# A fused attention, gMLP and retrieval layer on one core: three input tiles load separately, behind pieces 20, 22 and 24, and are squared beside pieces 28 to 30

## The chip, the core and the metric

One core of a Trainium2 chip. The metric is the device time of one execution in microseconds; the profile's times are from one profiled execution of the same program.

## The reference

One layer of an encoder, float32, 512 positions of 2048 channels:

```
h = rms_norm(x)
q, k, v, u_g, v_g = split(h @ w_in)                  # 2048 -> 5120
y_sb = stick_breaking_attention(norm(q), norm(k), v) # 8 heads of 128, blocks of 128 positions
y_sg = chunked_spatial_gating(gelu(u_g), gelu(v_g))  # gMLP, blocks of 128 positions
x = x + concat(rms_norm(y_sb), rms_norm(y_sg)) @ w_out
x = x + peer_ffn(rms_norm(x))                        # 16 of 16384 experts per head and position
```

In the attention `z = q k^T / sqrt(128)`, `log_sigmoid(-z)` is summed from the right over the earlier positions, and the weight is `exp(log_sigmoid(z) + sum)`.

## The kernel before, in words

**Tiles and order.** The 512 positions are 4 tiles of 128. Tile 0, called A, runs ahead of tiles 1 to 3, called B, so that its retrieval of experts can run on the other engines beside B's projections. The order is: A's input projection, B's first quarter of it, A's output projection, A's query, the rest of B, and the experts. Every engine's order is written out by hand in its own block (SyncE from L424, GpSimd from L558, ScalarE from L656, VectorE from L1063, TensorE from L1605); the engines meet through semaphores only.

**Pieces.** The weights stream as pieces of 128x2048 float32 (1 MB). A's input projection is pieces 0 to 39, in ten groups of four (a group i is 512 output columns: q, q, k, k, v, v, gate, gate, u, u). Of each piece ScalarE makes a rounded copy, hi (`hi_upto`, L660), and VectorE the rest, lo (`lo_upto`, L1067), which takes the place of the raw piece. TensorE (`piece_a`, L1625) then makes 12 matmuls of 128x512. Pieces 0 to 35 rotate over six places, and SyncE's `load_upto` (L428) issues piece n when TensorE has freed the place (piece n - 6) and ScalarE has made hi of piece n - 4:

```
if before >= 0:
    sp_eng.wait_ge(freed[SLOT[before]], USE[before])
if n < IN_B0 and USE[n] > 1:
    sp_eng.wait_ge(hi_ok[SLOT[n]], USE[n] - 1)
```

**ScalarE** (L742) goes group by group: hi of the pieces up to 4i + 5, then the evacuation of group i (`evac_a`, L696, with the squares of the heads), then what belongs to the attention: after group 5 the turned q and k (qTA, kT0), after 6 the softplus parts of z (sptA: Abs, Exp, Ln), after 7 the root of the gate's statistics and the weights' Exp, after 8 the result.

**VectorE** (L1118 to L1169) makes lo pieces, with other work between them at written places: the norms of q and k, the squares of x0B (L1138, `junk_x` takes the products), the softplus sum and its mask (spA, L1151 and L1154), the block mask on z (L1157), the gate's norm. **TensorE** (L1675) adds after group 5 the turning of q and k, after 6 z, after 7 the tail sums from spA (L1702), after 8 the attention's product and the turning of x0B into bT.

**x0B** holds tiles 1 to 3 of the input (3 MB). It is loaded behind piece 17 (L469), squared beside pieces 20 to 22, and read by TensorE from L1712 on, with the diagonals that VectorE makes from its inverse norms (L1149). **The gMLP parameters** sgwA and sgnA (0.5 MB each, L472 and L473) are loaded when the squares are made, between pieces 27 and 28; VectorE reads them from L1159 on. In memory junk_x lay at 120 KB, where sgwA and gA come later; qA and kA lie at 180 and 184 KB.

The wait of group i's evacuation is for its fourth piece:

```
wait_piece(act, IN_A + 4 * i + 3)
```

Of the kernel before, what the change touches and what calls it, by code (L numbers as in the profile page):

```python
# [5 lines left out]
ALU = mybir.AluOpType  # L6
ACT = mybir.ActivationFunctionType
AX_X = mybir.AxisListType.X
F32 = mybir.dt.float32
# [3 lines left out]
P = 128  # L13
SEQ = 512
D = 2048
KD = D // P
HEADS = 8
# [19 lines left out]
TB = NB // P  # L37
# [129 lines left out]
def layer(nc, x, nm, nf, ny, qn, kn, sgn, sgw, sgb, keys, w_in, w_out, w_q, pu, u_rows, pv, v_rows, nf_row, out):  # L167
# [6 lines left out]
    def at(name, shape, dt, kb):  # L174
        return nc.alloc_sbuf_tensor_at(name, shape, dt, offset=16512 + int(kb * 1024))
# [7 lines left out]
    def place(n):  # L183
        return PLACE[n]
# [4 lines left out]
    aT_lo = at("aT_lo", [P, KD, P], F32R, 140)  # L189

    junk_in = at("junk_in", [P, D], F32, 48)
    junk_x = at("junk_x", [P, D], F32, 120)
    qTA = at("qTA", [P, HEADS, P], F32, 48)
    sptA = at("sptA", [P, HEADS, P], F32, 52)
    spA = at("spA", [P, HEADS, P], F32, 56)
    x0B = at("x0B", [P, TB, D], F32, 96)
# [66 lines left out]
    keep = at("keep", [P, P], F32, 193.5)  # L263
    block_m = at("block_m", [P, P], F32, 194)
# [39 lines left out]
    with ExitStack() as ctx:  # L304
# [6 lines left out]
        s_xa, s_xb, s_sgp = sem("x_a_loaded"), sem("x_b_loaded"), sem("gmlp_loaded")  # L311
# [15 lines left out]
        qk_a, qkT_a, qkT_a_out = sem("qk_a_normed"), sem("qk_a_turned"), sem("qk_a_copied")  # L327
# [67 lines left out]
        def bcast(ap, shape, *axes):  # L395
            for a in axes:
                ap = ap.unsqueeze(a)
            return ap.broadcast_to(shape)
# [26 lines left out]
        def _(sp_eng):  # L425
            cursor = [0]

            def load_upto(last):  # L428
                while cursor[0] <= min(last, N_PIECES - 1):
                    n = cursor[0]  # L430
                    cursor[0] += 1
                    before = PREV_AT[n]
# [5 lines that stand above are left out]
                    if n < IN_B0:  # L438
                        src = w_in[4 * IN_ORDER[n // 4] + n % 4]
                    elif n < OUT_A:  # L440
                        src = w_in[n - IN_B0]
                    elif n < IN_B1:
                        src = w_out[n - OUT_A]
                    elif n < QUERY_A:
                        src = w_in[4 + n - IN_B1]
                    elif n < IN_B2:
                        src = w_q[n - QUERY_A]
                    elif n < OUT_B:
                        m = n - IN_B2 + 6
                        src = w_in[4 * IN_ORDER[m // 4] + m % 4]  # L450
                    elif n < QUERY_B:
                        src = w_out[n - OUT_B]
                    elif n < AHEAD:
                        src = w_q[n - QUERY_B]
                    elif n < DOWN:
                        src = pu[n - AHEAD]
                    elif n < BOTH:
                        src = pv[n - DOWN]
                    elif n < LAST:
                        m = (n - BOTH) // 2  # L460
                        src = pv[V_BOTH + m] if (n - BOTH) % 2 else pu[PRE + m]
                    else:
                        src = pv[NK - GROUP + n - LAST]
                    sp_eng.dma_start(ring_raw[place(n)][:], src).then_inc(full[SLOT[n]], 16)

            by_tile = x.rearrange("(t p) d -> p t d", p=P)
            sp_eng.dma_start(xA[:], x[0:P, :]).then_inc(s_xa, 16)
            load_upto(17)
            sp_eng.dma_start(x0B[:], by_tile[:, 1:4, :]).then_inc(s_xb, 16)  # L469
            load_upto(27)  # L470
            sp_eng.wait_ge(row_sq[IN_NORM_B], TB)
            sp_eng.dma_start(sgwA[:], sgw).then_inc(s_sgp, 16)  # L472
            sp_eng.dma_start(sgnA[:], sgn).then_inc(s_sgp, 16)  # L473
# [183 lines left out]
        def _(act):  # L657
# [9 lines left out]
            def root(stage, n):  # L667
                act.wait_ge(var_made, stage + 1)
                act.activation(ss_of(stage, n), ss_of(stage, n), ACT.Sqrt).then_inc(rooted, 1)
# [72 lines left out]
            for i in range(10):  # L742
                if i < 9:
                    hi_upto(4 * i + 5)
                    evac_a(i)
                if i == 3:
                    act.wait_ge(st_var, 1)
                    act.activation(statA[:, 0:2, :], statA[:, 0:2, :], ACT.Sqrt).then_inc(st_root, 1)
                elif i == 5:
                    act.wait_ge(qkT_a, 8)  # L750
                    act.activation(qTA[:], ps[:, 4:6, :].rearrange("p b (h n) -> p (b h) n", h=4), ACT.Copy, scale=qgain)\
                       .then_inc(qkT_a_out, 1)
                    act.wait_ge(qkT_a, 16)
                    act.activation(kT0[:], ps[:, 6:8, :].rearrange("p b (h n) -> p (b h) n", h=4), ACT.Copy, scale=kgain)\
                       .then_inc(qkT_a_out, 1)
                    root(IN_NORM_B, TB)
                elif i == 6:
                    zA = ps[:, 2:4, :].rearrange("p b (h n) -> p (b h) n", h=4)
                    act.wait_ge(z_a, 1)
                    act.activation(sptA[:], zA, ACT.Abs).then_inc(z_a_ln, 1)  # L760
                    act.wait_ge(z_a_ln, 1)
                    act.activation(sptA[:], sptA[:], ACT.Exp, scale=-1.0).then_inc(z_a_ln, 1)
                    act.wait_ge(z_a_ln, 2)
                    act.activation(sptA[:], sptA[:], ACT.Ln, bias=1.0).then_inc(z_a_ln, 1)
                elif i == 7:
                    act.wait_ge(st_var, 2)
                    act.activation(statA[:, 2, :], statA[:, 2, :], ACT.Sqrt).then_inc(st_root, 1)
                    act.wait_ge(zb_a, 1)
                    act.activation(sptA[:], zA, ACT.Exp).then_inc(w_a, 1)
                elif i == 8:  # L770
                    act.wait_ge(pv_a, 1)
                    act.activation(qA[:], ps[:, 5:7, :].rearrange("p b n -> p (b n)"), ACT.Copy).then_inc(y_a, 1)
                    act.wait_ge(y_a, 1)
                    act.activation(junkA[:], qA[:], ACT.Square, accum_out=ss_of(MIX_NORM_A, 2)[:, 0:1])\
                       .then_inc(row_sq[MIX_NORM_A], 1)
                    turn_hi_b(IN_NORM_B, 0, 8)
                    hi_upto(39)
                    turn_hi_b(IN_NORM_B, 8, KD)
                    hi_upto(41)
# [284 lines left out]
        def _(dve):  # L1064
            cursor = [0]

            def lo_upto(last):  # L1067
                while cursor[0] <= last:
                    n = cursor[0]
                    cursor[0] += 1  # L1070
                    if lo_on_pool(n):
                        continue
                    s = place(n)
                    dve.wait_ge(hi_ok[SLOT[n]], USE[n])
                    dve.tensor_tensor(ring_lo[s][:], ring_raw[s][:], ring_hi[s][:].bitcast(F32), ALU.subtract)\  # L1075
                       .then_inc(lo_ok[SLOT[n]], 1)
# [50 lines left out]
            for j, src in ((0, qA), (1, kA)):  # L1127
                heads = src[:].rearrange("p (h c) -> p h c", h=HEADS)
                dve.tensor_tensor(heads, heads, bcast(statA[:, j, :], [P, HEADS, HD], 2), ALU.mult).then_inc(qk_a, 1)
            zA = ps[:, 2:4, :].rearrange("p b (h n) -> p (b h) n", h=4)  # L1130

            dve.wait_ge(s_xb, 16)
            for t in range(TB):
                lo_upto(20 + t)
                if t:
                    dve.wait_ge(row_sq[IN_NORM_B], t)
                x_t = x0B[:, t, :]
                dve.tensor_tensor_reduce(out=junk_x[:], in0=x_t, in1=x_t, scale=1.0, scalar=0.0, op0=ALU.mult,  # L1138
                                         op1=ALU.add, accum_out=ss_of(IN_NORM_B, TB)[:, t:t + 1])\
                   .then_inc(row_sq[IN_NORM_B], 1)  # L1140
            dve.wait_ge(row_sq[IN_NORM_B], TB)
            dve.tensor_scalar(ss_of(IN_NORM_B, TB), ss_of(IN_NORM_B, TB), 1.0 / D, EPS, ALU.mult, ALU.add)\
               .then_inc(var_made, 1)
            lo_upto(29)
            dve.wait_ge(rooted, IN_NORM_B + 1)
            dve.reciprocal(ss_of(IN_NORM_B, TB), ss_of(IN_NORM_B, TB)).then_inc(inverted, 1)
            dve.wait_ge(inverted, IN_NORM_B + 1)
            dve.wait_ge(turned[IN_NORM_A], KD)
            diagonals(IN_NORM_B, TB)  # L1149
            dve.wait_ge(z_a_ln, 3)  # L1150
            dve.scalar_tensor_tensor(out=spA[:], in0=zA, scalar=0.0, in1=sptA[:], op0=ALU.max, op1=ALU.add)\  # L1151
               .then_inc(sp_a, 1)
            dve.wait_ge(sp_a, 1)
            dve.tensor_tensor(spA[:], spA[:], bcast(keep[:], [P, HEADS, P], 1), ALU.mult).then_inc(sp_a, 1)  # L1154
            lo_upto(33)
            dve.wait_ge(tails_a, 1)
            dve.tensor_tensor(zA, zA, bcast(block_m[:], [P, HEADS, P], 1), ALU.add).then_inc(zb_a, 1)  # L1157
            invert_stats(statA[:, 2, :], SQ_A[7])
            dve.wait_ge(s_sgp, 32)  # L1159
            dve.memset(sgwA[64:128, :, 0:64], 0.0).then_inc(s_sgm, 1)  # L1160
# [945 lines left out]
```

## Time and profile before

| what | us |
|---|---|
| median of three runs | 3003.98 |
| lowest and highest run | 3002.12, 3006.79 |
| the profiled execution, its own time | 3010.59 |
| its span in the trace | 3008.9 |

The span runs from the first to the last instruction of the trace; the time has 1.7 us more around it. TensorE's busy time is a model of its pipelined matmuls. "hi" appears in the rows as ring_hi, "lo" as ring_lo, raw pieces as ring_raw. In a timeline a row can merge several instructions of one kind (xN).

### The profile page before, as it was taken

The numbers are of one execution on the slowest core, as the hardware profiler recorded it, in microseconds if no ns is written. First come the engines' busy times: TensorE is split into PE (matmuls) and PEld (weight loads), VectorE is DVE, ScalarE is ACT, GpSimd is POOL, SyncE is SP. The second block draws the span as 40 slices with busy tenths as digits, with TensorE's granted clock in tenths as the row PEclk, the third lists the DMA queues.
The fourth block names the chain that finished last, engine by engine and source line by source line (L and its number), as shares of the span: only waits on it lengthen the run. The fifth ranks groups of instructions, "written<-read, shape, count | busy, mean of one in ns | idle before, by whom it ended". The sixth has DMA issues, their size and how long they took to land.

```text
span 3008.9 us, 43140 instructions
## 1 busy us (share of the span) xinstructions
PE 2873.1 (95%) x17781; PEld 2716.2 (90%) x17781; DVE 2236.0 (74%) x3112; ACT 1187.2 (39%) x1390; POOL 1531.7 (51%) x628
## 2 busy tenths in 40 slices
PE   7899999978989989999899999999999999999998
PEld 6677788856869989999899899999999999999998
DVE  6756577776777789998786577777677777777886
ACT  7755532457233333333333333333333333333331
POOL 0000163321333468872333578788766776766662
PEclk9999999999999999999999999999999999999999
DMA  9637538854796866666788899999999999999996
GB/s 372 258 142 286 215 129 346 331 219 179 302 349 263 321 225 232 235 217 239 295 310 330 321 363 363 358 366 354 360 351 368 397 359 380 363 371 375 347 364 218
DMA packets 183932, 915.75 MB, mean 304 GB/s; under 512 B 16944, under 2 KB 76448, under 8 KB 78272
## 3 DMA queue, kind: packets, MB, share of 16 engines
q1 hardware_dynamic: 115888, 485.79, 43.1%
q0 software_dynamic: 56112, 406.05, 35.5%
q10 hardware_dynamic: 11808, 22.29, 1.9%
q8 instruction: 74, 1.21, 0.2%
q14 instruction: 50, 0.41, 0.0%
HBM read 872.31 MB, written 41.68 MB: 304 GB/s over the span
## 4 chain that ended last, share of the span: by engine, by line
PE 67%; DVE 17%; DMA 8%; ACT 5%; issue 2%; POOL 1%; SPq 0%; DVEq 0%; ACTq 0%
PE ps L1647 11%; PE ps L1995 9%; PE ps L1997 9%; PE ps L1996 9%; PE ps L1927 5%; PE ps L1928 5%; PE ps L1926 5%; PE ps L1911 4%; DVE ring_lo L1075 4%; PE ps L1634 3%; DMA ring_raw<-peer_u 2%; DMA rows<-peer_u_rows,idx_far 2%; DVE rows L1302 2%; PE ps L1969 2%; ACT ring_hi L665 2%
## 5 line engine op out<-in xcount | busy, mean ns | idle before, releaser
L590 POOL TENSOR_TENSOR ring_lo<-ring_raw,ring_hi 128x2048 fp32r<-128x2048 f32 x215 | 1035.2, 4815 | 715.7 <-ACT ring_hi L665 712.8
L665 ACT ACTIVATE ring_hi<-ring_raw 128x2048 fp32r<-128x2048 f32 x400 | 761.4, 1916 | 622.0 <-DMA ring_raw<-peer_u 203.9
L1926 PE MATMUL ps<-bT_hi,ring_hi 128*128 128x320 f32 x2048 | 642.5, 314 | 5.7 <-DVE ring_lo L1075 3.2
L1995 PE MATMUL ps<-a_hi,ring_hi 128*128 128x320 f32 x2048 | 634.7, 310 | 10.9 <-DVE a_lo L1486 4.2
L1927 PE MATMUL ps<-bT_lo,ring_hi 128*128 128x320 f32 x2048 | 635.4, 310 | 0.0
L1928 PE MATMUL ps<-bT_hi,ring_lo 128*128 128x320 f32 x2048 | 635.1, 310 | 0.0
L1996 PE MATMUL ps<-a_lo,ring_hi 128*128 128x320 f32 x2048 | 632.9, 309 | 0.0
L1997 PE MATMUL ps<-a_hi,ring_lo 128*128 128x320 f32 x2048 | 632.8, 309 | 0.0
L1075 DVE TENSOR_TENSOR ring_lo<-ring_raw,ring_hi 128x2048 fp32r<-128x2048 f32 x185 | 446.8, 2431 | 218.6 <-ACT ring_hi L665 218.3
L618 POOL DMA_INDIRECT rows<-peer_u_rows,idx_far x128 | 228.0, 1781 | 446.0 <-DVE z_far L1302 405.5
L1995 PEld LDWEIGHTS ps<-a_hi,ring_hi 128*128 128x128 f32 x2048 | 384.4, 188 | 17.2 <-issue 9.8
L1926 PEld LDWEIGHTS ps<-bT_hi,ring_hi 128*128 128x128 f32 x2048 | 387.4, 189 | 6.2 <-issue 6.1
L1927 PEld LDWEIGHTS ps<-bT_lo,ring_hi 128*128 128x128 f32 x2048 | 387.2, 189 | 0.0
L1928 PEld LDWEIGHTS ps<-bT_hi,ring_lo 128*128 128x128 f32 x2048 | 386.6, 189 | 0.0
L1996 PEld LDWEIGHTS ps<-a_lo,ring_hi 128*128 128x128 f32 x2048 | 384.5, 188 | 0.0
L1997 PEld LDWEIGHTS ps<-a_hi,ring_lo 128*128 128x128 f32 x2048 | 384.4, 188 | 0.0
L1302 DVE CUSTOM_DVE_ANT_0 rows<-rows,h_far 128x2048 f32<-128x2048 f32 x128 | 324.0, 2546 | 59.5 <-DMA rows<-peer_u_rows,idx_far 58.7
L1540 DVE TENSOR_TENSOR yT<-ps,yT 128x320 f32<-128x320 f32 x496 | 232.2, 485 | 167.4 <-PE ps L1997 159.9
L1312 DVE SCALAR_TENSOR_TENSOR ps<-rows,a_far,ps 128x2048 f32<-128x2048 f32 x127 | 298.2, 2348 | 14.9 <-DMA rows<-peer_v_rows,idx_far 13.0
L618 POOL DMA_INDIRECT rows<-peer_v_rows,idx_far x128 | 136.7, 1068 | 170.2 <-DVE ps L1312 111.6
L1647 PE MATMUL ps<-ring_hi,bT_hi 128*128 128x512 f32 x660 | 187.2, 392 | 10.7 <-DVE ring_lo L1075 10.0
L1647 PE MATMUL ps<-ring_lo,bT_hi 128*128 128x512 f32 x660 | 186.1, 390 | 0.0
(297 smaller groups left out, 3697.0 us busy)
## 6 DMA issues: line engine op xcount, KB each, us to landing
ring_raw<-peer_u SPq DMA_DIRECT2D x128, 1024.0 KB
ring_raw<-peer_v SPq DMA_DIRECT2D x128, 1024.0 KB
ring_raw<-w_in SPq DMA_DIRECT2D x80, 1024.0 KB
ring_raw<-w_out SPq DMA_DIRECT2D x32, 1024.0 KB
ring_raw<-w_query SPq DMA_DIRECT2D x32, 1024.0 KB
g_pair<-gates_scratch SPq DMA_DIRECT2D x64, 320.0 KB
gelu_scratch<-ahead ACTq DMA_DIRECT2D x72, 160.0 KB
g_in<-gelu_scratch SPq DMA_DIRECT2D x72, 160.0 KB
```

Of the source, the lines that this page charges most:

```text
L590: pool.tensor_tensor(ring_lo[s][:], ring_raw[s][:], ring_hi[s][:].bitcast(F32), ALU.subtract)\
L618: pool.indirect_dma_start(out=dst[:], out_offset=None, in_=u_rows if kind == "u" else v_rows, in_offset=bass.IndirectOffsetOnAxis(ap=idx_f ...
L665: act.activation(ring_hi[place(n)][:], ring_raw[place(n)][:], ACT.Copy).then_inc(hi_ok[SLOT[n]], 1)
L1075: dve.tensor_tensor(ring_lo[s][:], ring_raw[s][:], ring_hi[s][:].bitcast(F32), ALU.subtract)\
L1302: dve.tensor_tensor_reduce(out=src, in0=src, in1=h_far[:] if kind == "u" else acc, scale=1.0, scalar=0.0, op0=ALU.mult, op1=ALU.add, accum ...
L1647: last = pe.matmul(ps[:, bank + t, :], w[:, k, t * P:(t + 1) * P], m[s][:, cols], start=first, stop=end)
L1926: pe.matmul(dst, hi[:, e], bT_hi[:, k, 0:NEAR], start=(k == 0), stop=False)
L1927: pe.matmul(dst, hi[:, e], bT_lo[:, k, 0:NEAR], start=False, stop=False)
L1928: last = pe.matmul(dst, lo[:, e], bT_hi[:, k, 0:NEAR], start=False, stop=(k == KD - 1))
L1995: pe.matmul(dst, hi[:, col], a_hi[:, par, e, :], start=(e == 0), stop=False)
L1996: pe.matmul(dst, hi[:, col], a_lo[:, par, e, :], start=False, stop=False)
L1997: last = pe.matmul(dst, lo[:, col], a_hi[:, par, e, :], start=False, stop=(e == GROUP - 1))
```

## The change

The one load of x0B becomes three, one for each tile, behind pieces 20, 22 and 24; the second and the third wait until the one before has landed. The gMLP parameters are issued behind piece 32 instead of 27, still after a wait for the squares. On VectorE the softplus sum and its mask come behind lo 27; then come lo 28, square of tile 1, lo 29, square of tile 2, lo 30, square of tile 3, lo 31 to 33, the block mask, and only then the inverse norms and the diagonals. On ScalarE the root of the norms moves from the end of group 5 to group 7, behind its evacuation. junk_x moves to 180 KB, on the place of qA and kA, so the squares wait until TensorE has turned both.

```diff
--- before.py
+++ after.py
@@ -189,7 +189,7 @@
     aT_lo = at("aT_lo", [P, KD, P], F32R, 140)
 
     junk_in = at("junk_in", [P, D], F32, 48)
-    junk_x = at("junk_x", [P, D], F32, 120)
+    junk_x = at("junk_x", [P, D], F32, 180)
     qTA = at("qTA", [P, HEADS, P], F32, 48)
     sptA = at("sptA", [P, HEADS, P], F32, 52)
     spA = at("spA", [P, HEADS, P], F32, 56)
@@ -465,9 +465,12 @@
 
             by_tile = x.rearrange("(t p) d -> p t d", p=P)
             sp_eng.dma_start(xA[:], x[0:P, :]).then_inc(s_xa, 16)
-            load_upto(17)
-            sp_eng.dma_start(x0B[:], by_tile[:, 1:4, :]).then_inc(s_xb, 16)
-            load_upto(27)
+            for t in range(TB):
+                load_upto(20 + 2 * t)
+                if t:
+                    sp_eng.wait_ge(s_xb, 16 * t)
+                sp_eng.dma_start(x0B[:, t, :], by_tile[:, t + 1, :]).then_inc(s_xb, 16)
+            load_upto(32)
             sp_eng.wait_ge(row_sq[IN_NORM_B], TB)
             sp_eng.dma_start(sgwA[:], sgw).then_inc(s_sgp, 16)
             sp_eng.dma_start(sgnA[:], sgn).then_inc(s_sgp, 16)
@@ -753,7 +756,6 @@
                     act.wait_ge(qkT_a, 16)
                     act.activation(kT0[:], ps[:, 6:8, :].rearrange("p b (h n) -> p (b h) n", h=4), ACT.Copy, scale=kgain)\
                        .then_inc(qkT_a_out, 1)
-                    root(IN_NORM_B, TB)
                 elif i == 6:
                     zA = ps[:, 2:4, :].rearrange("p b (h n) -> p (b h) n", h=4)
                     act.wait_ge(z_a, 1)
@@ -763,6 +765,7 @@
                     act.wait_ge(z_a_ln, 2)
                     act.activation(sptA[:], sptA[:], ACT.Ln, bias=1.0).then_inc(z_a_ln, 1)
                 elif i == 7:
+                    root(IN_NORM_B, TB)
                     act.wait_ge(st_var, 2)
                     act.activation(statA[:, 2, :], statA[:, 2, :], ACT.Sqrt).then_inc(st_root, 1)
                     act.wait_ge(zb_a, 1)
@@ -1128,10 +1131,17 @@
                 heads = src[:].rearrange("p (h c) -> p h c", h=HEADS)
                 dve.tensor_tensor(heads, heads, bcast(statA[:, j, :], [P, HEADS, HD], 2), ALU.mult).then_inc(qk_a, 1)
             zA = ps[:, 2:4, :].rearrange("p b (h n) -> p (b h) n", h=4)
-
-            dve.wait_ge(s_xb, 16)
+            lo_upto(27)
+            dve.wait_ge(z_a_ln, 3)
+            dve.scalar_tensor_tensor(out=spA[:], in0=zA, scalar=0.0, in1=sptA[:], op0=ALU.max, op1=ALU.add)\
+               .then_inc(sp_a, 1)
+            dve.wait_ge(sp_a, 1)
+            dve.tensor_tensor(spA[:], spA[:], bcast(keep[:], [P, HEADS, P], 1), ALU.mult).then_inc(sp_a, 1)
+
+            dve.wait_ge(qkT_a, 16)
             for t in range(TB):
-                lo_upto(20 + t)
+                lo_upto(28 + t)
+                dve.wait_ge(s_xb, 16 * (t + 1))
                 if t:
                     dve.wait_ge(row_sq[IN_NORM_B], t)
                 x_t = x0B[:, t, :]
@@ -1141,20 +1151,14 @@
             dve.wait_ge(row_sq[IN_NORM_B], TB)
             dve.tensor_scalar(ss_of(IN_NORM_B, TB), ss_of(IN_NORM_B, TB), 1.0 / D, EPS, ALU.mult, ALU.add)\
                .then_inc(var_made, 1)
-            lo_upto(29)
+            lo_upto(33)
+            dve.wait_ge(tails_a, 1)
+            dve.tensor_tensor(zA, zA, bcast(block_m[:], [P, HEADS, P], 1), ALU.add).then_inc(zb_a, 1)
             dve.wait_ge(rooted, IN_NORM_B + 1)
             dve.reciprocal(ss_of(IN_NORM_B, TB), ss_of(IN_NORM_B, TB)).then_inc(inverted, 1)
             dve.wait_ge(inverted, IN_NORM_B + 1)
             dve.wait_ge(turned[IN_NORM_A], KD)
             diagonals(IN_NORM_B, TB)
-            dve.wait_ge(z_a_ln, 3)
-            dve.scalar_tensor_tensor(out=spA[:], in0=zA, scalar=0.0, in1=sptA[:], op0=ALU.max, op1=ALU.add)\
-               .then_inc(sp_a, 1)
-            dve.wait_ge(sp_a, 1)
-            dve.tensor_tensor(spA[:], spA[:], bcast(keep[:], [P, HEADS, P], 1), ALU.mult).then_inc(sp_a, 1)
-            lo_upto(33)
-            dve.wait_ge(tails_a, 1)
-            dve.tensor_tensor(zA, zA, bcast(block_m[:], [P, HEADS, P], 1), ALU.add).then_inc(zb_a, 1)
             invert_stats(statA[:, 2, :], SQ_A[7])
             dve.wait_ge(s_sgp, 32)
             dve.memset(sgwA[64:128, :, 0:64], 0.0).then_inc(s_sgm, 1)
```

## Rows read from the trace of the kernel before

**Rows 1.** The page: its head and the line of TensorE in its first section.

```profile
span 3008.9 us, 43140 instructions
...
PE 2873.1 (95%) x17781; PEld 2716.2 (90%) x17781; DVE 2236.0 (74%) x3112; ACT 1187.2 (39%) x1390; POOL 1531.7 (51%) x628
```

**Rows 2.** Windows: length; busy PE, PEld, DVE, ACT, POOL (count); PEclk, DMA share, GB/s.

```profile
60.00:80.00 20.00, 15.58 (x62) 12.40 (x61) 15.75 (x10) 10.47 (x15) 0.00 (x0) 0.91 1.00 408
...
120.00:145.00 25.00, 22.08 (x76) 16.85 (x77) 19.77 (x20) 18.01 (x21) 0.00 (x0) 0.84 0.62 232
145.00:215.00 70.00, 67.46 (x378) 58.40 (x376) 35.05 (x52) 39.38 (x77) 0.00 (x0) 1.00 0.37 136
```

**Rows 3.** Chain of waits, 55 to 250 us: start us, us, what.

```profile
57.69 3.07 PE ps L1634 x12
...
60.78 13.12 DMA ring_raw<-w_in
...
91.65 3.04 PE ps L1634 x12
...
102.00 5.79 PE ps L1634 x24
...
120.14 7.83 PE ps L1634 x24
...
137.94 7.36 PE ps L1634 x24
```

**Rows 4.** Timeline of DVE: start us, us, engine, line, operation, tiles, count [idle before].

```profile
67.05 1.22 DVE L1129 TENSOR_TENSOR kA<-kA,small 128x1024 f32<-128x1024 f32 x1
...
78.08 2.28 DVE L1138 CUSTOM_DVE_ANT_0 junk_x<-x0B 128x2048 f32<-128x2048 f32 x1
...
80.29 2.29 DVE L1075 TENSOR_TENSOR ring_lo<-ring_raw,ring_hi 128x2048 fp32r<-128x2048 f32 x1
...
86.91 2.28 DVE L1138 CUSTOM_DVE_ANT_0 junk_x<-x0B 128x2048 f32<-128x2048 f32 x1
...
108.67 0.68 DVE L1088 TENSOR_SCALAR diag<-ident,small 128x128 f32<-128x128 f32 x3
...
117.80 8.89 DVE L1075 TENSOR_TENSOR ring_lo<-ring_raw,ring_hi 128x2048 fp32r<-128x2048 f32 x4
```

**Rows 5.** DMA issues up to 250 us: tiles, queue, count, KB, median us to landing.

```profile
xA<-x SPq DMA_DIRECT2D x1, 1024.0 KB, 4.9
sgwA<-sg_w SPq DMA_DIRECT2D x1, 512.0 KB, 4.1
sgnA<-sg_norm SPq DMA_DIRECT2D x1, 512.0 KB, 6.6
```

**Rows 6.** Timeline of ACT, 68 to 134 us.

```profile
68.97 1.91 ACT L665 ACTIVATE ring_hi<-ring_raw 128x2048 fp32r<-128x2048 f32 x1 [3.38 <-DMA ring_raw<-w_in]
...
76.46 1.92 ACT L665 ACTIVATE ring_hi<-ring_raw 128x2048 fp32r<-128x2048 f32 x1 [0.63 <-DMA ring_raw<-w_in]
...
94.73 0.60 ACT L701 ACTIVATE vA<-ps 128x512 f32<-128x512 f32 x1 [5.63 <-PE ps L1634]
...
96.61 1.11 ACT L754 ACTIVATE kT<-ps,small 128x1024 f32<-128x1024 f32 x1
...
114.31 1.06 ACT L764 ACTIVATE sptA<-sptA 128x1024 f32<-128x1024 f32 x1
...
127.99 0.60 ACT L701 ACTIVATE gA<-ps 128x512 f32<-128x512 f32 x1 [4.12 <-PE ps L1634]
...
129.91 1.28 ACT L767 ACT_TABLE_LOAD   x1
...
132.73 1.03 ACT L769 ACTIVATE sptA<-ps 128x1024 f32<-128x1024 f32 x1
```

**Rows 7.** Timeline of SP's queue: the transfer into sgwA, and piece 33.

```profile
89.23 0.33 SPq L472 DMA_DIRECT2D sgwA<-sg_w  x1
...
107.80 0.33 SPq L464 DMA_DIRECT2D ring_raw<-w_in  x1
```

## The prediction

> The profiled execution took 3010.59 us for a span of 3008.9 [rows 1], 6.6 us above the median of the three runs shown (3003.98). All sums are differences of this one trace and are then added to the median. About 0.2% (6.0 us) is what a measurement of this kernel can tell from no change.
>
> **What bounds the kernel now.** I read the page first: TensorE is busy 95% of the span [rows 1], so the question is what a late start costs it. Then the windows: between 145 and 215 us TensorE is busy 67.46 of 70 us [rows 2]. That stretch follows the edited code and can give back at most 2.5 us; what the first 145 us lose or win is carried to the end. Then the chain of waits for the first 150 us: it shows where TensorE stands still. Pieces are the 1 MB blocks of the weights; "hi" is ScalarE's rounding of one, "lo" VectorE's rest. The difference between 24 and 12 matmuls (5.79 and 3.07) is one piece on TensorE, 2.72 us [rows 3]. TensorE stops in four places:
> - behind piece 17, where the chain is a transfer of 13.12 us: the 3 MB of x0B stand in front of the pieces [rows 3]. In this stretch the DMA share is 1.00 [rows 2].
> - before piece 23, until 91.65 [rows 3]: VectorE makes squares between its lo pieces, and a pair takes 4.4 us (three squares start at 78.08 to 86.91) against 2.72 of a piece on TensorE [rows 4].
> - from the end of 29 to 120.14, behind softplus; pieces 30 and 31 then take 7.83 us, not 5.79.
> - before 34, until 137.94 [rows 3].
> In the last two a part of the time runs at the lower of the clock's two levels (1.2 of 2.4 GHz): the window 120 to 145 has a mean grant of 0.84 [rows 2], after TensorE had stood.
>
> **Part 1: transfers by tile, up to the end of piece 27 (now 107.79, [rows 3]).** Piece 14 ends at 60.76, so 17 ends at 68.9 in both kernels. Unqueued, 1 MB lands 4.9 us after its issue (xA) [rows 5]; queued, they land 2.5 us apart (four hi pieces, each started by its landing, from 68.97 to 76.46) [rows 6]. Without x0B ahead, 18 to 20 land by 65.6 (60.78 + 4.8) and VectorE is the limit: it ends kA at 68.3, makes lo 18 by 70.5, and TensorE starts 18 at 70.6 [rows 4]. It runs 18 to 23 without a gap (lo pieces come every 2.2 us: four in 8.89): 70.6 + 6 x 2.72 = 86.9.
> The queue behind piece 20 is now: tile 1, 21, 22, tile 2, 23, 24, tile 3, 25: eight transfers of 2.5, so 25 lands at 65.6 + 20 = 85.6. SP's new waits (tile 2 for tile 1, tile 3 for tile 2) hold pieces 23 to 25 behind them, but tile 1 lands at 68.1, tile 2 at 75.6, and other pieces are in flight each time, so I cost them at nothing; the cover is that standing queue. Without it each costs the unqueued part, 4.9 - 2.5 = 2.4 us.
> ScalarE ends hi 25 at 87.5, then does evacuation, qTA and kT0 (94.73 to 97.72 now, of which 0.3 a wait) to 90.2, hi 26 to 92.1; lo 26 is there at 94.4 [rows 6]. TensorE has ended 25 by then (since 86.9 it had transposes and two pieces, 5.4), so 26 and 27 end at **99.9**. Gain: **7.9 us**. Lower bound 6.5 (some landings 1 to 1.5 later); upper 9.5, if TensorE ran on without any stop but the 11.6 us per four pieces.
>
> The Trainium skill bears here ("DMA: Bandwidth & Descriptors", Anatomy of one DMA, and Rules for kernel authors): a DMA costs a fixed 2.0 us beside its bytes, and small transfers are to be coalesced. By it, an estimate, two of three tiles that wait for the one before would cost 4 us more than one transfer of 3 MB. The trace agrees on the single transfer and bears against the sum, since queued landings are 2.5 apart.
>
> **Part 2: from the end of 27, called X, to piece 33.** Now lo 28 and 29 are made ahead of softplus; in the change VectorE waits for softplus first. ScalarE's side is unchanged: the last step ends at 115.37 = X + 7.6, the two spA operations take 2.4 (lo 30 starts at 117.80) [rows 4], [rows 6]. So lo 28 runs from X + 10.0 to X + 12.3, and TensorE, which had pieces 28 and 29 for this time, stands. Then come square, lo 29, square, lo 30, square, lo 31, lo 32: lo 29 at 16.8, lo 30 at 21.2, the last square at 23.4, lo 31 at 25.7, lo 32 at 27.9 (all after X).
> On SP's queue the load of piece 33, now issued at X (107.80) [rows 7], stands behind the two parameter transfers, and these behind the third square: issue at X + 23.4. What is late next is piece 33. Bounds for its landing: 2 MB alone in the queue, 2 x 2.5 + 2.4 = 7.4; or as now, where sgnA is in 0.3 + 6.6 = 6.9 behind the issue of sgwA [rows 5], [rows 7] and one piece follows at 2.5: 9.4, with a piece ahead of all. I take 8.6, nearer the second, as the same two transfers are in it: X + 32.0. Queued behind it are 34 to 36 (they land 2.5 apart, no more in the way). Hi 33 takes 1.9 to X + 33.9, lo 33 2.3 to 36.25.
>
> **Part 3: piece 33 to piece 34.** ScalarE's code has hi 33 ahead of the evacuation of group 7, so this too starts at X + 33.9: Gelu's table 1.28, evacuation and squares 1.9 (127.99 to 129.90), Sqrt's table 1.28, the moved root 0.2: X + 38.6 [rows 6]. The root shares that table with the next one, so moving it adds no table; leaving group 5 it saves 0.1. VectorE answers with reciprocal (0.2), three diagonals (0.7) and the variance (0.2), now ahead of the second root and so on the path: 1.1. Then root 0.2, Exp's table 1.28, Exp 1.0: X + 42.3. Hi 34 1.9, lo 34 2.3: TensorE starts 34 at **X + 46.5**. Now it starts at 137.94 = X + 30.15 [rows 3]. Loss: **16.3 us**, of which 9.7 would be there even with 33 in time: then lo 33 comes at X + 30.1, the evacuation waits for 31 (X + 28.5), and the same steps from there start 34 at X + 39.9; the late load adds 6.6.
> That the squares leave pieces 20 to 23, junk_x on qA's and kA's place (VectorE's wait for the transposes is met by then) and the block mask (beside ScalarE) cost nothing; the cover is VectorE's and ScalarE's idle time.
> Clock: TensorE stands from X + 39 to X + 46.5. Now 34 and 35 take 7.36 behind 2.8 us of standing, 30 and 31 7.83 behind 5.1 [rows 3]. Pieces 28 to 32 can run slow without harm (3 us of slack before 33). For 34 and 35 I take + 0.5, between 0 and 3.5 (all of both at half the clock, 2 x 5.44 = 10.9).
>
> **Sum:** - 7.9 + 16.3 + 0.5 = + 8.9. Span 3017.8; against the median **3012.9 us**.
>
> **Rivals.**
> 1. The tiles' waits drain the queue. Two times 2.4 us on landings 23 to 25, all before hi 25, which has no slack behind it: + 4.8, so 3017.7. Against it stands a DMA share of 1.00. Chance 0.07. The rule of the Trainium skill cited above is of this kind.
> 2. Not slower: the late piece 33 is absorbed. Place: ScalarE's wait at hi 33. It decides by whether 33 lands by X + 25.9, when lo 33 would still be in time. For it: TensorE's own work after X (six pieces, the score and tail products) is only some 20 us of the 46, so the critical steps are short ones, of which I may have put some in line that overlap. Price: only the 9.7 of the order on VectorE is lost, + 1.8, 3005.8; with the clock's losses of now (7.83 and 7.36 against 5.79, together 3.6) gone as well, - 1.8, 3002.2. Against: the order on SP, and 23.4 + 7.4 is over 25.9. Chance 0.15, most of it within 0.2%, 0.04 faster.
> 3. The gain of part 1 is smaller and more of the clock is lost: gain 6.5, clock 3.5, landing 9.4, so 16.3 + 0.8 + 3.5 - 6.5 = + 14.1, 3018.1. Chance 0.1.
> Forecast, with the sum between + 5 and + 12: 0.68.
>
> **Numbers.** The range goes from 3005.0 (rival 2's upper part) to 3018.5 (rival 3 and 1). Slower by over 0.2% (over + 6.0): forecast's part above 6, 0.6, and rivals 1 and 3: 0.77. Within: 0.19. Faster: 0.04.
>
> **What would show it.** In the changed profile: no transfer of 3 MB into x0B; piece 27's end near 100; TensorE without work from about 102 to 112; SP's issue of sgwA near 123.3; a gap on ScalarE of some 19 us ended by the load of w_in near 132; piece 34 starting near 146.4 instead of 137.94, and everything behind it shifted by the same 8 to 9 us. Wrong would be: ScalarE not waiting for piece 33, or a shift at 34 that is gone at 215.

## The result and the profile after

Four runs of the changed kernel take 3018.94 us in the median (3016.39 to 3024.26), four of the kernel before 3003.78. The ratio is 1.0043, interval 1.0025 to 1.0062: slower by some 13 us. In twelve more runs of the same kernel (e10 below) it is 1.0035, interval 1.0019 to 1.0051. The forecast was + 8.9 us, 3012.9, in a range of 3005.0 to 3018.5. The median stands 0.4 us above that range, the time that the ratio gives on 3003.98 (3016.9) within it; the direction is as forecast.

The chain of waits of the changed kernel, up to 250 us, answers to [rows 3] ("..." marks rows left out; L1638 is L1634 of before, L668 L665, L1078 L1075, L1148 L1138):

```profile
18.64 11.21 PE ps L1638 x48
...
58.87 3.05 PE ps L1638 x12
...
62.31 10.01 DMA x0B<-x
...
72.33 7.45 DMA x0B<-x
...
80.21 9.48 DMA ring_raw<-w_in
...
98.31 5.79 PE ps L1638 x24
...
114.10 2.29 DVE ring_lo L1078
...
125.13 2.29 DVE junk_x L1148
...
127.45 0.33 SPq L475
127.78 0.05 issue
127.83 0.43 SPq L476
...
128.36 7.61 DMA ring_raw<-w_in
...
150.40 7.49 PE ps L1638 x24
```

Piece 27 ends at 104.10 (98.31 + 5.79), 3.7 us earlier than before. Behind it the chain goes through lo 28, the squares, the parameters' issue on SyncE and the transfer of piece 33; piece 34 starts at 150.40, against 137.94 in [rows 3]: 12.5 us late. The first 48 matmuls, pieces 0 to 3, tell how much of this is the execution's own. In the same view of the kernel before they stand as:

```profile
17.44 11.24 PE ps L1634 x48
```

Piece 3 ends at 28.7 and at 29.85 us. No edit acts there, so 1.2 us are taken off: the change costs **11.3 us at piece 34**. In the tables below all is therefore counted from the end of piece 3, and X is the end of piece 27.

ScalarE's timeline from 74 us on answers to [rows 6]; its first four rows are the landings of pieces 21, 23, 24 and 25, used further below:

```profile
74.82 1.92 ACT L668 ACTIVATE ring_hi<-ring_raw 128x2048 fp32r<-128x2048 f32 x1 [2.67 <-DMA ring_raw<-w_in]
...
82.27 1.92 ACT L668 ACTIVATE ring_hi<-ring_raw 128x2048 fp32r<-128x2048 f32 x1 [2.41 <-DMA ring_raw<-w_in]
84.76 1.91 ACT L668 ACTIVATE ring_hi<-ring_raw 128x2048 fp32r<-128x2048 f32 x1 [0.57 <-DMA ring_raw<-w_in]
89.72 1.91 ACT L668 ACTIVATE ring_hi<-ring_raw 128x2048 fp32r<-128x2048 f32 x1 [3.04 <-DMA ring_raw<-w_in]
...
111.58 5.50 ACT L668 ACTIVATE ring_hi<-ring_raw 128x2048 fp32r<-128x2048 f32 x3
135.99 1.91 ACT L668 ACTIVATE ring_hi<-ring_raw 128x2048 fp32r<-128x2048 f32 x1 [18.92 <-DMA ring_raw<-w_in]
137.92 1.28 ACT L704 ACT_TABLE_LOAD   x1
139.21 0.60 ACT L704 ACTIVATE gA<-ps 128x512 f32<-128x512 f32 x1
141.14 1.28 ACT L672 ACT_TABLE_LOAD   x1
142.43 0.21 ACT L672 ACTIVATE small<-small 128x3 f32<-128x3 f32 x1
...
145.20 1.02 ACT L772 ACTIVATE sptA<-ps 128x1024 f32<-128x1024 f32 x1
```

The wait of 18.92 us is the one forecast (some 19 us). What stands behind it (evacuation, two roots, the weights' Exp, hi 34 at 146.12) had its inputs earlier and waits only for its turn in the queue. Windows (columns as in [rows 2]; the first two are used in the last section):

```profile
0.00:60.00 60.00, 46.01 (x205) 37.96 (x206) 39.47 (x36) 44.43 (x66) 6.52 (x21) 1.00 0.91 342
62.00:95.00 33.00, 30.39 (x140) 24.52 (x139) 24.28 (x14) 20.69 (x23) 0.00 (x0) 1.00 1.00 416
...
100.00:120.00 20.00, 9.33 (x42) 7.76 (x42) 8.72 (x7) 15.89 (x19) 0.00 (x0) 0.74 0.30 116
120.00:145.00 25.00, 19.05 (x69) 13.46 (x67) 17.25 (x19) 7.87 (x15) 0.00 (x0) 0.93 0.63 252
145.00:155.00 10.00, 4.60 (x13) 3.65 (x14) 8.95 (x12) 9.69 (x7) 0.00 (x0) 0.66 0.49 178
155.00:225.00 70.00, 68.89 (x385) 59.92 (x384) 36.99 (x53) 36.78 (x67) 0.00 (x0) 1.00 0.35 127
```

TensorE works 9.33 of 20 us between 100 and 120 with a mean grant of 0.74, and the 70 us behind 155 hold no room to give anything back.

**How the shift travels.** The first load of an expert matrix for the way down (`ring_raw<-peer_v`) is issued at 1655.7 us before and at 1668.4 after: 12.7 later. From there on single executions differ. The spans are 3008.9 and 3014.7, only 5.8 apart, while the profiled execution of e10 has its first such load at 1670.7 and a span of 3022.3. One execution thus tells the local shift to some 1.5 us (11.3 here, 12.7 in e10, both at piece 34), and the total only within several us; the ratios come from the runs.

### The profile page after: what moved, and what is told of

Read it like the earlier page. It is cut to its first block, busy times and chain, and to the rows that moved or that the text cites. A ratio compares the mean times of both kernels' runs of the same rounds, so it can differ in the third digit from the quotient of the medians.

```text
span 3014.7 us, 43144 instructions
## 1 busy us (share of the span) xinstructions
PE 2870.0 (95%) x17781; PEld 2713.4 (90%) x17781; DVE 2212.5 (73%) x3112; ACT 1187.3 (39%) x1390; POOL 1528.4 (51%) x628
## 4 chain that ended last, share of the span: by engine, by line
PE 67%; DVE 16%; DMA 9%; ACT 5%; issue 2%; POOL 1%; SPq 0%; ACTq 0%; DVEq 0%
PE ps L1651 10%; PE ps L1999 10%; PE ps L2000 10%; PE ps L2001 10%; PE ps L1931 5%; PE ps L1932 5%; PE ps L1930 5%; PE ps L1915 4%; PE ps L1638 3%; DVE ring_lo L1078 3%; DVE rows L1306 3%; DMA rows<-peer_u_rows,idx_far 2%; DMA ring_raw<-peer_u 2%; ACT ring_hi L668 2%; PE ps L1973 2%
## 5 line engine op out<-in xcount | busy, mean ns | idle before, releaser
L668 ACT ACTIVATE ring_hi<-ring_raw 128x2048 fp32r<-128x2048 f32 x400 | 762.2, 1917 | 691.0 <-DMA ring_raw<-peer_u 225.4
L1078 DVE TENSOR_TENSOR ring_lo<-ring_raw,ring_hi 128x2048 fp32r<-128x2048 f32 x185 | 429.7, 2337 | 229.8 <-ACT ring_hi L668 229.8
L621 POOL DMA_INDIRECT rows<-peer_u_rows,idx_far x128 | 221.5, 1730 | 452.8 <-DVE z_far L1306 414.4
L1999 PEld LDWEIGHTS ps<-a_hi,ring_hi 128*128 128x128 f32 x2048 | 384.4, 188 | 12.3 <-issue 8.8
L1651 PE MATMUL ps<-ring_hi,bT_hi 128*128 128x512 f32 x660 | 188.6, 394 | 13.1 <-DVE ring_lo L1078 12.3
```

The lines of the kernel that those rows point to most:

```text
L621: pool.indirect_dma_start(out=dst[:], out_offset=None, in_=u_rows if kind == "u" else v_rows, in_offset=bass.IndirectOffsetOnAxis(ap=idx_f ...
L668: act.activation(ring_hi[place(n)][:], ring_raw[place(n)][:], ACT.Copy).then_inc(hi_ok[SLOT[n]], 1)
L1651: last = pe.matmul(ps[:, bank + t, :], w[:, k, t * P:(t + 1) * P], m[s][:, cols], start=first, stop=end)
L1999: pe.matmul(dst, hi[:, col], a_hi[:, par, e, :], start=(e == 0), stop=False)
```

## The experiments

The theory after the first comparison: the loss sits in two steps behind X, VectorE's order (softplus ahead of lo 28 and 29) and, on top of it, the load of piece 33 behind the squares; the gain ahead of X is limited by transfers. The rivals are in the expectations. The times in the table are from one profile of each kernel; the ratios are from the timed runs, each against runs of the kernel before made beside it:

| kernel | end of piece 3 | X | X from piece 3 | 34 starts | 34 from X | ratio to before (95%) |
|---|---|---|---|---|---|---|
| before | 28.7 | 107.8 | 79.1 | 137.9 | 30.2 | 1 |
| changed | 29.9 | 104.1 | 74.3 | 150.4 | 46.3 | 1.0043 (1.0025 to 1.0062) |
| e10, changed again | 29.8 | 105.7 | 76.0 | 151.7 | 46.0 | 1.0035 (1.0019 to 1.0051) |
| e2, tiles without waits | 28.7 | 102.8 | 74.1 | 149.2 | 46.4 | one run, 3009.61 |
| e1, parameters free | 29.4 | 104.1 | 74.7 | 144.2 | 40.1 | 1.0018 (1.0004 to 1.0032) |
| e4, softplus behind 29 | 29.4 | 103.4 | 74.0 | 148.8 | 45.4 | 1.0038 (1.0024 to 1.0051) |
| e5, e1 and e4 | 30.9 | 103.7 | 72.7 | 138.2 | 34.5 | 0.9993 (0.9977 to 1.0009) |
| e6, one transfer behind 17 | 31.3 | 107.7 | 76.4 | 153.3 | 45.6 | 1.0050 (1.0034 to 1.0067) |
| e3, tiles behind 27 to 29 | 29.3 | 100.7 | 71.4 | 147.4 | 46.7 | 1.0032 (1.0014 to 1.0049) |
| e7, squares in gaps | 29.1 | 104.0 | 74.9 | 134.8 | 30.8 | 0.9985 (0.9970 to 1.0000) |
| e8, e7 with tiles behind 27 to 29 | 31.2 | 102.6 | 71.4 | 135.1 | 32.5 | 0.9978 (0.9965 to 0.9990) |
| e9, e7 with tiles behind 29 to 31 | 29.7 | 101.1 | 71.4 | 132.1 | 31.0 | 0.9959 (0.9942 to 0.9977) |

How far one profile can be trusted is seen in the table itself. Up to X seven kernels do the same (changed, e10, e1, e4, e5, e7, and e2 but for its waits), and X from piece 3 lies between 72.7 and 76.0. Behind X five have the changed kernel's order (changed, e10, e2, e6, e3), and 34 from X lies between 45.6 and 46.7. In e5, e6 and e8 piece 3 is late by some 1.6 us more because pieces 0 to 3 took 12.8 us on TensorE instead of 11.2. In e5 nothing of this is left at X, which lies with e1, e4 and e7 when it is counted from the start of piece 0 on TensorE (85.6 us, against 85.3 to 86.1), so its 72.7 is no gain.

### e1: the parameters without the wait for the squares

```diff
             load_upto(32)
-            sp_eng.wait_ge(row_sq[IN_NORM_B], TB)
             sp_eng.dma_start(sgwA[:], sgw).then_inc(s_sgp, 16)
```

> The changed kernel without SyncE's wait for the squares ahead of the gMLP parameters; they and piece 33 are issued when piece 26 is freed and piece 27 is freed. X is the end of piece 27 on TensorE. Theory 'late piece 33' (two losses in series: VectorE's order costs 9.7, the late load 6.6 more): piece 34 starts at X + 39.9 instead of X + 46.3, ScalarE has no wait for a transfer after X, and the time falls by 6 to 7 us against the changed kernel. Theory 'VectorE's order alone' (the late load is hidden by the squares): piece 34 stays at X + 46, no difference. X itself stays at 103 to 104.

Piece 34 starts at X + 40.1 where X + 39.9 was expected. ScalarE's timeline:

```profile
111.58 7.30 ACT L667 ACTIVATE ring_hi<-ring_raw 128x2048 fp32r<-128x2048 f32 x4
118.89 1.28 ACT L703 ACT_TABLE_LOAD   x1
132.97 0.60 ACT L703 ACTIVATE gA<-ps 128x512 f32<-128x512 f32 x1 [12.80 <-PE ps L1637]
```

Four hi pieces now stand in a row (33 among them), and the wait is for TensorE's piece 31, not for a transfer. So 6.2 of the 16.1 us behind X are the late load, well outside the scatter of 45.6 to 46.7; the theory that VectorE's order alone costs the time falls. The timed runs lean the same way (1.0018 against 1.0043 and 1.0035), but their intervals overlap.

### e4: softplus behind lo 29, the wait kept

```diff
-            lo_upto(27)
+            lo_upto(29)
             dve.wait_ge(z_a_ln, 3)
...
             for t in range(TB):
-                lo_upto(28 + t)
+                lo_upto(30 + t)
```

> The changed kernel with VectorE's softplus sum and mask behind lo 29, as before the change, and the squares beside pieces 30 to 32; SyncE's wait is kept. Theory 'late piece 33': the third square ends at X + 23.4 as in the changed kernel, so piece 33 lands at the same X + 32 and piece 34 starts at X + 46: undoing VectorE's order alone gives back nothing (within 1 us), though TensorE has pieces 28 and 29 earlier. Theory 'VectorE's order alone': piece 34 starts near X + 36 and the time falls by some 10 us.

ScalarE waits almost as long as in the changed kernel, and piece 34 starts at X + 45.4:

```profile
134.41 1.91 ACT L668 ACTIVATE ring_hi<-ring_raw 128x2048 fp32r<-128x2048 f32 x1 [17.99 <-DMA ring_raw<-w_in]
```

TensorE has pieces 28 and 29 done some 13 us earlier and gains next to nothing by it: 0.9 us at piece 34, of which 0.2 lie outside the scatter of the kernels with the changed order, and a ratio of 1.0038 beside 1.0035 and 1.0043. Seen alone, this edit would have acquitted VectorE's order.

### e5: both edits

The diffs of e1 and e4 together.

> Both edits together: the softplus behind lo 29, squares beside 30 to 32, and no wait of SyncE for the squares. Theory 'late piece 33' with the order on VectorE behind it: piece 34 starts at X + 34.6, 11.9 us less than the changed kernel, more than the sum of the two single edits (6.6 and 0). With X at 104 that is near 138.7, so the time is that of the kernel before, within 3 us. If the two losses simply added, it would be the sum of what the two single edits show.

Piece 34 starts at X + 34.5 where 34.6 was expected: 11.8 us off the changed kernel's 46.3, while the single edits give 6.2 and 0.9. The two losses are two paths to the same instruction, hi 33 on ScalarE and what is queued behind it; with one open the other sets the time. The ratio, 0.9993 (0.9977 to 1.0009), cannot be told from the kernel before and lies clear of the changed kernel's in e10 (1.0019 to 1.0051).

### e2: the tiles without the waits between them

```diff
             for t in range(TB):
                 load_upto(20 + 2 * t)
-                if t:
-                    sp_eng.wait_ge(s_xb, 16 * t)
                 sp_eng.dma_start(x0B[:, t, :], by_tile[:, t + 1, :]).then_inc(s_xb, 16)
...
             dve.wait_ge(qkT_a, 16)
+            dve.wait_ge(s_xb, 16 * TB)
             for t in range(TB):
                 lo_upto(28 + t)
-                dve.wait_ge(s_xb, 16 * (t + 1))
```

> The changed kernel without SyncE's two waits of a tile's load for the one before; VectorE waits for all three tiles at once, which is over long before its squares. Theory 'standing queue': the landings stay 2.5 us apart, piece 25 lands within 1 us of 89.7 and piece 27 ends within 1 us of 104. Theory 'the waits drain the queue': piece 25 lands 4 to 5 us earlier and piece 27 ends up to 4.8 us earlier.

The landings of pieces 21, 23, 24 and 25 on ScalarE:

```profile
73.54 1.92 ACT L666 ACTIVATE ring_hi<-ring_raw 128x2048 fp32r<-128x2048 f32 x1 [2.52 <-DMA ring_raw<-w_in]
...
81.01 1.92 ACT L666 ACTIVATE ring_hi<-ring_raw 128x2048 fp32r<-128x2048 f32 x1 [2.27 <-DMA ring_raw<-w_in]
83.49 1.92 ACT L666 ACTIVATE ring_hi<-ring_raw 128x2048 fp32r<-128x2048 f32 x1 [0.57 <-DMA ring_raw<-w_in]
88.48 1.91 ACT L666 ACTIVATE ring_hi<-ring_raw 128x2048 fp32r<-128x2048 f32 x1 [3.07 <-DMA ring_raw<-w_in]
```

All four stand 1.2 to 1.3 us earlier than in the changed kernel (74.82 to 89.72 above), which is what piece 3 is earlier (28.7 against 29.85). The spacing is the same, about 2.5 for one transfer and 5.0 over a tile. The waits between tiles cost nothing that shows, and the first rival of the prediction, with 4.8 us, falls. The fixed 2.0 us for each DMA that the Trainium skill gives ("DMA: Bandwidth & Descriptors", Anatomy of one DMA, a section on DMAs issued from GpSimd; the loads here are issued from SyncE) is not seen in the sum here: xA, alone in its queue, takes 4.9 us [rows 5], while these, several in flight, land 2.5 apart.

### e6: x0B by one transfer behind piece 17

```diff
-            for t in range(TB):
-                load_upto(20 + 2 * t)
-                if t:
-                    sp_eng.wait_ge(s_xb, 16 * t)
-                sp_eng.dma_start(x0B[:, t, :], by_tile[:, t + 1, :]).then_inc(s_xb, 16)
+            load_upto(17)
+            sp_eng.dma_start(x0B[:], by_tile[:, 1:4, :]).then_inc(s_xb, 16)
```

VectorE waits for this one transfer ahead of its squares, which stay beside 28 to 30.

> The changed kernel with x0B loaded by one transfer of 3 MB behind piece 17, as before the change; everything else as in the changed kernel. Theory 'the gain came from moving the squares': piece 25 lands within 2.5 us of 89.7, since as many bytes stand ahead of it, VectorE no longer makes squares between lo 20 and lo 23, and X (the end of piece 27) is 103 to 105, as in the changed kernel; the time is the same. Theory 'the split by tile brought it': X goes back to 107 to 108 and the time is some 4 us over the changed kernel.

Neither theory as stated: X is 107.7, but 2.7 us of that stand at piece 3 already. From piece 3 on it is 76.4, against 79.1 in the kernel before and 74.3 and 76.0 (e10) in the changed kernel. In the chain the load of piece 18 takes 13.81 us behind the 3 MB, as that of piece 20 takes 13.12 in [rows 3], and then TensorE runs without a stop:

```profile
58.07 13.81 DMA ring_raw<-w_in
...
76.19 18.56 PE ps L1635 x72
94.75 1.75 PE ps L1692 x16
96.49 11.22 PE ps L1635 x48
```

The start of piece 18 on TensorE parts the two effects. Behind piece 3 it comes after 44.9 us in e6 and 44.7 in the kernel before (73.33), after 41.8 and 41.9 in the changed kernel and e10 (71.68 and 71.61): loading the tiles later brings 2.8 us here. From there to X e6 takes 31.5 us and the kernel before 34.5: without the squares between the lo pieces, 3.0 less. The changed kernel takes 32.4 and e10 34.1, since their tiles stand between pieces 20 and 25, and so give back 0.9 to 2.6 of the 2.8. Whether the split by tile pays over one transfer is thus not shown, by these profiles or by the runs (1.0034 to 1.0067 against 1.0019 to 1.0051).

### e3: the tiles behind 27, 28 and 29

```diff
-                load_upto(20 + 2 * t)
+                load_upto(27 + t)
```

> The changed kernel with the three tiles behind pieces 27, 28 and 29. Theory 'transfers set X' (in the changed kernel hi 25 waits for its landing): without 3 MB ahead piece 25 lands 5 us or more earlier, ScalarE waits for no transfer from piece 22 to 27, and X falls from 104.1 to 100 or 101; the order behind X stays (piece 34 at X + 46), so the time falls by 3 to 4 us. Theory 'the order of ScalarE and VectorE sets X': X stays within 1 us of 104.

X falls to 100.7, 71.4 behind piece 3, and ScalarE's hi 22 to 25 follow on one another:

```profile
77.37 7.32 ACT L668 ACTIVATE ring_hi<-ring_raw 128x2048 fp32r<-128x2048 f32 x4
90.64 3.71 ACT L668 ACTIVATE ring_hi<-ring_raw 128x2048 fp32r<-128x2048 f32 x2
```

So the tiles' 3 MB ahead of piece 25 cost 2.9 us (74.3 - 71.4), or 4.6 by e10's 76.0, and 71.4 is 7.7 under the kernel before. The time was expected to fall by 3 to 4 us; the ratio, 1.0032, cannot be told from e10's 1.0035.

### e7, e8 and e9: the squares in VectorE's idle time

The parts of the change that pay are kept, and each step gets a place where its engine waits anyway. VectorE's order in e7:

```diff
-            lo_upto(27)
+            lo_upto(29)
+            dve.wait_ge(qkT_a, 16)
+            square_x(0)
+            square_x(1)
             dve.wait_ge(z_a_ln, 3)
...
             lo_upto(33)
+            square_x(2)
...
             dve.wait_ge(tails_a, 1)
```

`square_x` is the square of one tile, as written before. The scaling of the variances comes behind `square_x(2)`, the inverse norms and the diagonals behind the gate's norm, the root on ScalarE behind that of the gate's statistics, and the parameters behind piece 33 without a wait. The tiles' loads stay behind 20, 22 and 24; in e8 they go behind 27, 28 and 29, in e9 behind 29, 30 and 31.

> The changed kernel's transfers by tile, but VectorE makes two squares behind lo 29, where it waits for softplus, and the third behind lo 33, where it waits for the tail sums; inverse norms and diagonals come behind the gate's norm, the parameters behind piece 33 without a wait for the squares. X stays at 104. If the cost of the change is only where the steps stand in the queues, nothing is late behind X: piece 34 starts at X + 30.5 as before the change (X + 30.2), near 134.5 instead of 137.9, so the time is 3 to 4 us under that of the kernel before. If the squares cost wherever they stand (3 x 2.2 us), piece 34 starts at X + 37.

> As e7, with the tiles behind pieces 27, 28 and 29. Theory 'transfers set X': X near 100.5, piece 34 near 131, 7 us under the kernel before. If X is set by the engines' order, as e7 (3 to 4 us under).

In e7 piece 34 starts at X + 30.8 (30.5 expected): the squares cost nothing in those places. In e8 X is where e3 has it, but the start of 34 is X + 32.5, 2 us late; ScalarE's timeline has the reason, hi 29 behind its landing and group 6's evacuation behind hi 29:

```profile
101.55 1.91 ACT L667 ACTIVATE ring_hi<-ring_raw 128x2048 fp32r<-128x2048 f32 x1 [3.08 <-DMA ring_raw<-w_in]
103.48 1.28 ACT L703 ACT_TABLE_LOAD   x1
104.77 0.60 ACT L703 ACTIVATE gA<-ps 128x512 f32<-128x512 f32 x1
```

> As e8, with the tiles behind pieces 29, 30 and 31. In e8 hi 29 waited for its landing behind a tile (101.52) and stands ahead of group 6's evacuation, so softplus began 2 us late. Theory 'hi 29 is what was late': here 29 lands by 97, piece 27's end stays where it is in e8 (71.4 us behind the end of piece 3, against 79.1 in the kernel before), and piece 34 starts at X + 30.5 instead of X + 32.5: 7 to 8 us under the kernel before. Theory 'the pieces behind 29 become late instead': hi 30 or 31 waits for its landing and piece 34 stays at X + 32 or more.

Piece 34 starts at 132.10, X + 31.0. Its chain has no transfer between 60 and 132 us, and two of VectorE's squares lie in its wait for softplus, which shrinks to 2.17 us (6.05 before):

```profile
71.50 16.62 PE ps L1640 x72
88.12 1.75 PE ps L1697 x16
89.86 11.23 PE ps L1640 x48
...
113.46 8.58 PE ps L1640 x24
...
132.10 7.38 PE ps L1640 x24
```

```profile
101.80 2.29 DVE L1141 CUSTOM_DVE_ANT_0 junk_x<-x0B 128x2048 f32<-128x2048 f32 x1
...
104.24 2.29 DVE L1141 CUSTOM_DVE_ANT_0 junk_x<-x0B 128x2048 f32<-128x2048 f32 x1
...
108.71 1.23 DVE L1148 SCALAR_TENSOR_TENSOR spA<-ps,sptA 128x1024 f32<-128x1024 f32 x1 [2.17 <-ACT sptA L765]
```

From piece 3 on, 34 starts 6.8 us earlier than before. The timed ratio is 0.9959 (0.9942 to 0.9977), 7 to 17 us: faster than both kernels, with a lower end that the local shift reaches; where the rest of the 12 us in the middle of that interval comes from was not settled. The profiled execution does not show it: it is the slowest of the twelve (3008.02, the others from 2988.79), its span is 3006.3, and its first `peer_v` load is issued at 1653.7, only 2.0 us earlier than before.

### e10: the changed kernel again

> The changed kernel once more, in more runs. In its first profile piece 34 starts 12.5 us later than in the kernel before, of which 1.2 stand already at the end of piece 3. The loss behind piece 3 should repeat: X near 74.3 us behind the end of piece 3 and piece 34 at X + 46.3, so a shift of 11 us there and a time 9 to 15 us over the kernel before. If the first profile was a chance, the shift at piece 34 differs by more than 2 us.

Piece 34 starts at X + 46.0. X is 76.0 behind piece 3, not 74.3: piece 25 lands at 91.4 instead of 89.7, behind the two tiles' transfers (10.99 and 7.99 us instead of 10.01 and 7.45). The shift at 34, from piece 3 on, is 12.7 us; the loss in the first profile was no chance, but at X the two executions of one kernel are 1.7 us apart.

## Why the prediction was right, and which term was off

- **Behind X: right in mechanism and size.** Forecast were lo 28 at X + 12.3, the third square at 23.4, the landing of 33 at 32.0, piece 34 at 46.5. Measured, with X = 104.1: 12.3 (116.39), 23.3 (127.42), 31.9 (135.97), 46.3. The bounds for the landing (7.4 and 9.4 behind the issue of sgwA) hold the measured 8.5.
- **The split into 9.7 and 6.6: right, but only in this order.** e1 shows 6.2 and leaves 9.9. That the order on VectorE costs nothing as long as the load is late was not in the prediction; e4 and e5 show it.
- **Part 1: a mis-sized term.** The gain was forecast as 7.9 with a lower bound of 6.5; it is 4.8 (79.1 - 74.3), in e10 3.1. The start of 18 was right (forecast 70.6, measured 71.68 with 1.2 of the execution's own). The step that failed is "18 to 20 land by 65.6": it took the queue to be empty at piece 18, as if each landing were 4.8 us behind its issue. ScalarE's first hi piece that waits for a landing is 21, at 74.82, with tile 1 and 21 behind 20 at 2.5 each, so 20 landed near 69.8, 4.2 us later than forecast, 1.2 of them the execution's own and 3.0 missing from the sum. Its issue is at 61.93, 7.9 us earlier, with 18 and 19 issued at 56.56 and 58.49: the queue was not empty (the twenty pieces issued in the first 60 us land 7.2 us behind their issue in the median). Tile 1 lands at 72.33 where 68.1 was forecast. All later landings, 25 among them (85.6 forecast, 89.7 measured), carry this. e3 confirms the rest: without the tiles in front of 25 the gain is 7.7.
- **Clock: + 0.5 forecast**, 0.13 measured on 34 and 35 (7.49 against 7.36), but 8.52 against 7.36 in e10 and 8.61 in e1, so between the bounds; it varies by execution.
- **Sum.** With the measured gain the forecast's own terms give - 4.8 + 16.3 + 0.1 = 11.6, and 11.3 is what the profile shows at piece 34. Against 3003.78 that is 3015, under the measured median of 3018.94; the interval of the ratio reaches down to 7.5 us. In e10 the shift is 12.7. The forecast gave its sum + 5 to + 12; that the time still lies in the whole range owes something to luck, as its upper end was drawn from rivals 1 and 3; rival 1 did not come, and rival 3 in one term of three.
- **The rivals.** Waits that drain the queue: refuted by e2. Absorption of the late piece 33: refuted, it landed 6 us behind the point of X + 25.9, and ScalarE waited 18.92 us. A smaller gain (rival 3, with 6.5): nearest in this term, but its other two terms did not come.

## What to carry to other kernels

A step moved in a hand-written order is priced by what stands behind it on every queue that it touches: here a load on SyncE got behind a wait for VectorE, and ScalarE's whole next group got behind that load. Two losses that end in the same instruction hide one another, so undo them singly and together before acquitting one. Look for the places where an in-order engine waits anyway: the same three squares lay on the path beside pieces 30 to 32 (34 at X + 34.5) and cost at most 0.6 us in the waits for softplus and the tails (X + 30.8 against X + 30.2). In the second case the inverse norms and the diagonals, some 0.8 us in e5's chain, had left the path too.

## What the runs showed of the hardware that was not expected

Transfers of 1 MB landed 2.5 us apart where the queue stood (62 to 95 us, share 1.00, 416 GB/s), and further apart where pieces went in as places came free. The window of the kernel before that answers to the first of the changed one:

```profile
0.00:60.00 60.00, 47.78 (x210) 39.49 (x211) 40.64 (x37) 45.47 (x66) 6.52 (x21) 1.00 0.93 359
```

In the first 60 us, with a piece issued whenever one is freed, the DMA engines are called busy 0.91 to 0.93 of the time and move 342 to 359 GB/s. These windows hold the start, where little is loaded, but from 30 to 40 us of the changed kernel the share is 0.95 and the rate 356 GB/s: the share is 5% under that of the standing queue, the rate 14%. So a share near 1 is by itself no sign that bytes move at full rate, and the rate of a standing queue gave landings too early where pieces go in one by one. Why the rate is lower there was not settled. The end of piece 3 also moves by 2.6 us from one execution to the next (28.7 to 31.3). It has to be taken off before local shifts are compared, and even then the two executions of the changed kernel are 1.7 us apart at X.
